# Gate projection as pairs of 64-row matmuls spread over the attention's steps; the depthwise convolution in one lump per block

**Trace summary.** The page is one execution under the profiler, slowest core; times in us unless marked ns, Lnnn a source line. Parts: engine busy times, 40 slices in busy tenths (PEclk is TensorE's granted clock), DMA queues, the critical chain, the costliest instruction groups (busy, mean ns, idle before and its releaser), DMA issues.

```text
span 3665.3 us, 106128 instructions; the slowest of 8 cores (3633.4 to 3665.3 us)
## 1 busy us (share of the span) xinstructions
PE 3334.2 (91%) x41048; PEld 1978.0 (54%) x41048; DVE 1807.0 (49%) x3150; ACT 2148.5 (59%) x3124; POOL 1108.9 (30%) x1253
## 2 busy tenths in 40 slices
PE   7999959999989999899999699649999999998898
PEld 6555436666666666566677344324444444444443
DVE  0655214444444444333343355336676667765665
ACT  1666637777766777677777544235545555553553
POOL 0100012323223132331322277513333333333233
PEclk9999979999999999999999899879999999998899
DMA  8767683334333342632221599722111111111011
GB/s 189 148 143 155 156 165 97 95 93 122 71 87 98 81 133 72 109 82 70 65 58 34 165 308 307 243 99 69 41 42 63 64 52 47 52 53 53 30 58 41
DMA packets 265572, 376.76 MB, mean 103 GB/s; under 512 B 49102, under 2 KB 195370, under 8 KB 263994
## 3 DMA queue, kind: packets, MB, share of 16 engines
q1 hardware_dynamic: 242570, 320.64, 30.8%
q0 software_dynamic: 22512, 49.34, 7.7%
HBM read 287.19 MB, written 134.08 MB: 115 GB/s over the span
## 4 chain that ended last, share of the span: by engine, by line
PE 61%; ACT 12%; issue 9%; POOL 8%; DMA 5%; DVE 4%; SPq 1%; POOLq 0%; ACTq 0%; DVEq 0%
PE pO L1111 10%; PE pD L1749 10%; PE pS L1092 9%; PE pX L1129 8%; POOL actT L1707 6%; ACT PT L1212 6%; PE pM L55 4%; PE pa L55 3%; PE pb L55 3%; ACT ta L1841 2%; ACT ta L1820 2%; PE pX L1140 2%; PE pq L55 2%; PE pv L55 2%; PE pk L55 2%
## 5 line engine op out<-in xcount | busy, mean ns | idle before, releaser
L1212 ACT ACTIVATE PT<-pS 128x1024 bf16<-128x1024 f32 x1152 | 1108.3, 1025 | 433.1 <-PE pS L1092 432.3
L1111 PE MATMUL pO<-Vh,PT 64*128 64x129 bf16 x16384 | 665.6, 220 | 40.2 <-issue 30.7
L1111 PEld LDWEIGHTS pO<-Vh,PT 64*128 64x128 bf16 x16384 | 531.2, 96 | 51.8 <-issue 45.4
L1092 PE MATMUL pS<-qTt,kTh 64*128 64x128 bf16 x8192 | 418.6, 221 | 61.5 <-ACT PT L1212 37.2
L1707 POOL TENSOR_TENSOR actT<-ta,tb 128x510 bf16<-128x510 f32 (+2 forms) x242 | 284.1, 1174 | 483.3 <-ACT ta L1820 394.0
L1749 PE MATMUL pD<-wdn,actT 128*128 128x512 bf16 (+2 forms) x1804 | 401.1, 381 | 4.5 <-POOL actT L1707 4.5
L1903 DVE SCALAR_TENSOR_TENSOR ta<-pa,colsC,ta 128x510 f32<-128x510 f32 (+2 forms) x484 | 339.1, 701 | 108.0 <-ACT ta L1841 81.1
L1092 PEld LDWEIGHTS pS<-qTt,kTh 64*128 64x128 bf16 x8192 | 265.7, 96 | 233.5 <-issue 229.6
L1841 ACT ACTIVATE ta<-pa,colsC 128x510 f32<-128x510 f32 (+2 forms) x242 | 157.1, 649 | 375.9 <-POOL actT L1707 305.4
L1903 DVE SCALAR_TENSOR_TENSOR tb<-pb,colsC,tb 128x510 f32<-128x510 f32 (+2 forms) x484 | 337.6, 698 | 28.7 <-ACT tb L1841 2.0
L1129 PE MATMUL pX<-hTw,wg 128*128 128x512 bf16 x1280 | 339.7, 389 | 2.9 <-issue 1.6
(11 more groups left out here) (185 smaller groups left out, 4680.5 us busy)
## 6 DMA issues: line engine op xcount, KB each, us to landing
xt<-xs SPq DMA_DIRECT2D x40, 512.0 KB, 8.4
g_scr<-gt SPq DMA_DIRECT2D x160, 128.0 KB, 1.9
gr<-g_scr SPq DMA_DIRECT2D x80, 256.0 KB, 7.7
x3t<-xs SPq DMA_DIRECT2D x40, 512.0 KB, 6.6
x_scr<-x1t SPq DMA_DIRECT2D x40, 512.0 KB, 4.6
xh<-x_scr SPq DMA_DIRECT2D x39, 512.0 KB
xc<-gluT_scr SPq DMA_DIRECT2D x128, 135.0 KB, 3.4
wr<-w_ada SPq DMA_DIRECT2D x32, 512.0 KB, 6.7
```

The lines of the kernel that those rows point to most:

```text
L1092: last = T.matmul(b.pS[n % 2][:, a, t * 128:(t + 1) * 128], lhsT=keys(u, nt * ss + t)[a * 64:(a + 1) * 64, :], rhs=b.qTt[u % 4][a * 64:(a ...
L1111: last = T.matmul(b.pO[:, r, a * VW:a * VW + 129], lhsT=b.PT[n % 4][64 * r:64 * r + 64, a * 512 + t * 128:a * 512 + (t + 1) * 128], rhs=va ...
L1212: S.activation(out=b.PT[n % 4][:], in_=b.pS[n % 2][:].rearrange("p a q -> p (a q)"), func=AF.Exp, scale=0.125).then_inc(k.exp_done, 1)
```

**Timings so far.**

- time, median of 3 runs: 3663.18 us (3649.91 to 3735.6)
- profiled execution, its own time: 3666.89 us
- its span on the slowest core: 3665.3 us
- PE / ACT / DVE / POOL busy, whole span: 3334.2 / 2148.5 / 1807.0 / 1108.9 us
- side matmuls of the attention stage, first and last start: 490.6 and 2046.7 us
- gate matmuls (L1129), 1280 of them: busy 339.7 us
- convolution matmuls (L1140), 1536 of them: busy 86.1 us of their own
- granted TensorE clock, 700 to 1100 us: 0.97
- PE and ACT busy, 700 to 1100 us: 368.43 and 289.95 of 400 us

**Task.**

```python
def token_mixer(h, lp, lam, lam_init, ctx_k, ctx_v, rope):
    proj = h @ lp['w_in']                      # 1024 -> 4608 columns
    q, k, v = ...                              # 4 heads of 2 x 64, values of 128
    u = proj[..., 3 * ATTN_W:3 * ATTN_W + 2 * CONV_CH]
    g = proj[..., 3 * ATTN_W + 2 * CONV_CH:]   # the last 2048 columns: the gates
    ...
    o = diff_attention(q, keys, vals, lam)     # softmax(q1 k1) - lam * softmax(q2 k2), times v
    o = rmsnorm(o, lp['w_head_norm']) * (1.0 - lam_init)
    attn_out = o.reshape(B, T, ATTN_W) @ lp['w_attn_proj']
    glu = u[..., :CONV_CH] * jax.nn.sigmoid(u[..., CONV_CH:])
    cv = jax.nn.silu(layernorm(dwconv(glu, lp['w_conv_dw']), lp['conv_ln_g'], lp['conv_ln_b']))   # width 31
    conv_out = cv @ lp['w_conv_proj']
    merged = jax.nn.sigmoid(g[..., :D_MODEL]) * attn_out + jax.nn.sigmoid(g[..., D_MODEL:]) * conv_out
    return merged @ lp['w_out'], k, v
```

**Change tried.** A gate job now makes two gate blocks at once. The contraction over 1024 is cut into 16 chunks of 64 instead of 8 of 128; a part of the job is one pair of matmuls of 64 rows x 512 columns, one on the upper and one on the lower half of the rows, each for its own output block and into its own bank of `pX`. For this the activations stand twice in `hTw`, once in each half of the partitions, in one buffer instead of two, and the gate weights come from the host in their own layout. There are 16 such parts to a job and 80 jobs. A convolution block is one part of 32 matmuls. Side parts are no longer put at fixed steps: every step is credited an amount of time and parts are placed while credit is left. The four convolution blocks of a group stand ahead of its gates. In the first step of a half unit the side work now stands ahead of the weighted sum. Rows of the modulation are made as two halves of 256 columns.

```diff
-SIDE_PARTS = {"stat": 1, "gate": 2, "conv": 2, "outT": 1, "row": 2, "col": 2, "ckT": 2}
+SIDE_PARTS = {"stat": (1, 1.1), "gate": (16, 0.216), "conv": (1, 1.92), "outT": (1, 0.3), "row": (1, 1.0), "col": (1, 1.0)}
 LAG = 12
-
-
-def p2_lumps():
-
-    out = []
-    for u, (_, _, _, ns, _, n0) in enumerate(p2_units()):
-        for sub in range(2):
-            f, half = n0 + sub * (ns // 2), ns // 2
-            out += [f] if half == 1 else [f + 2, f + 4, f + 6, f + 8] if u % 2 == 0 and sub == 0 else [f + 2, f + 5, f + 8]
-    return [n for n in out if n >= 12]
...
     for g in range(NG):
-        for q in range(4):
-            work.append(("conv", g, q))
-            for j in range(4):
-                work.append(("gate", g, 4 * q + j))
-                if q == 0 and j == 1 and g >= 1:
-                    work.append(("stat", g - 1, 0))
-            x = (4 * g + q) // 3 - 1
-            if (4 * g + q) % 3 == 0 and 0 <= x < 8:
-                work.append((mod[x][0], mod[x][1], 0))
-    work.append(("stat", NG - 1, 0))
-    ends = {n + ns - 1 + LAG + 2: u for u, (_, _, _, ns, _, n) in enumerate(p2_units())}
-    lumps = set(p2_lumps())
-    out, pending, cur = [], [], None
+        work += [("conv", g, q) for q in range(4)]
+        for j in range(8):
+            work.append(("gate", g, j))
+            if j == 3:
+                work.append(("stat", g, 0))
+            if j == 6 and 1 <= g < 9:
+                work += [(mod[g - 1][0], mod[g - 1][1], s) for s in range(2 if mod[g - 1][0] == "row" else 1)]
+    units, owner = p2_units(), p2_owner()
+    weight = []
+    for n in range(NSTEP):
+        u, s = owner[n]
+        ns = units[u][3]
+        weight.append(0.0 if n < 16 or n >= NSTEP - 30 else 1.6 if ns == 2 else 1.9 if s % (ns // 2) == 0 else 0.8875)
+    total = sum(SIDE_PARTS[w[0]][0] * SIDE_PARTS[w[0]][1] for w in work) + len(units) * SIDE_PARTS["outT"][1]
+    rate = 1.12 * total / sum(weight)
+    ends = {n + ns - 1 + LAG + 2: u for u, (_, _, _, ns, _, n) in enumerate(units)}
+    out, pending, cur, owed, last = [], [], None, 0.0, [-9, -9]
     for n in range(NSTEP + 16):
+        owed = min(owed + rate * weight[n], 0.6) if n < NSTEP else 9.0
         if n in ends:
             pending.append(ends[n])
-        if n in lumps and (work or cur is not None):
+        while owed > 0 and (cur is not None or pending or work):
             if cur is None:
-                kind, a, b = work.pop(0)
-                cur = [kind, a, b, []]
+                kind, a, b = ("outT", pending[0], 0) if pending else work[0]
+                banks = (0, 1) if kind in ("gate", "row") else (0,) if last[0] <= last[1] else (1,)
+                if n < NSTEP and n < max(last[i] for i in banks) + 2:
+                    break
+                if pending:
+                    pending.pop(0)
+                else:
+                    work.pop(0)
+                cur = [kind, a, b, [], banks]
+            parts, cost = SIDE_PARTS[cur[0]]
             cur[3].append(n)
-            if len(cur[3]) == SIDE_PARTS[cur[0]]:
+            owed -= cost
+            if len(cur[3]) == parts:
                 out.append(tuple(cur))
+                for i in cur[4]:
+                    last[i] = n
                 cur = None
-        if cur is None and (n in lumps or n >= NSTEP - 20):
-            while pending:
-                out.append(("outT", pending.pop(0), 0, [n]))
     assert cur is None and not work and not pending, (cur, len(work), pending)
     return out
+
+
+def side_use(side, m, i):
+
+    return sum(1 for w in side[:m] if i in w[4])
+
+
+def side_mods(side):
+
+    return [m for m, w in enumerate(side) if w[0] == "col" or (w[0] == "row" and w[2] == 1)]
...
-    b.wg = sb("wg", [128, 8, 2048], BF16)
-    b.hTw = [sb(f"hTw{i}", [128, 8, 512], BF16) for i in range(2)]
+    b.wg = sb("wg", [128, 8, 16, 128], BF16)
+    b.hTw = sb("hTw", [128, 16, 512], BF16)
...
-    b.pX = [ps(f"pX{i}", [128, 512], F32) for i in range(2)]
+    b.pX = ps("pX", [128, 2, 512], F32)
...
     def load_h(g, part):
-        if g >= 2 and part == 0:
-            Y.wait_ge(k.side_mm, gates[16 * (g - 1) - 1] + 1)
-        Y.dma_start(out=b.hTw[g % 2][:, 2 * part:2 * part + 2, :],
-                    in_=k.hT_scr[2 * part:2 * part + 2, :, g * 512:g * 512 + 512].rearrange("c p t -> p c t")).then_inc(k.ld_h[g % 2], 16)
+        if g >= 1 and part == 0:
+            Y.wait_ge(k.side_mm, gates[8 * g - 1] + 1)
+        r, q = 64 * (part // 4), part % 4
+        Y.dma_start(out=b.hTw[r:r + 64, 4 * q:4 * q + 4, :].rearrange("p (k h) t -> p k h t", h=2),
+                    in_=k.hT_scr[2 * q:2 * q + 2, :, g * 512:g * 512 + 512].rearrange("k (h p) t -> p k h t", p=64)).then_inc(k.ld_h, 16)
...
-        kind, g, j, steps = side[m]
-        px = b.pX[m % 2]
-        if p == 0 and m >= 2:
-            T.wait_ge(k.side_free[m % 2], m // 2)
+        kind, g, j, steps, banks = side[m]
+        px = b.pX[:, banks[0], :]
+        if p == 0:
+            for i in banks:
+                if side_use(side, m, i) >= 1:
+                    T.wait_ge(k.side_free[i], side_use(side, m, i))
         if kind == "gate":
             if p == 0 and j == 0:
-                T.wait_ge(k.ld_h[g % 2], 64 * (g // 2 + 1))
-            if p == 0 and g == 0 and j % 4 == 0:
-                T.wait_ge(k.ld_w[j // 4], 32)
-            for kk in range(4 * p, 4 * p + 4):
-                last = T.matmul(px[:], lhsT=b.wg[:, kk, j * 128:(j + 1) * 128], rhs=b.hTw[g % 2][:, kk, :], start=(kk == 0), stop=(kk == 7))
+                T.wait_ge(k.ld_h, 128 * (g + 1))
+            if p == 0 and g == 0 and j % 2 == 0:
+                T.wait_ge(k.ld_w[j // 2], 32)
+            for r in range(2):
+                last = T.matmul(b.pX[:, r, :], lhsT=b.wg[64 * r:64 * r + 64, j, p, :], rhs=b.hTw[64 * r:64 * r + 64, p, :],
+                                start=(p == 0), stop=(p == 15), skip_group_check=True)
         elif kind == "conv":
             x = 4 * g + j
             if p == 0:
                 T.wait_ge(k.ld_xc[x % 2], conv_loads(x))
             if x == 0 and p == 0:
                 T.wait_ge(k.wc_done, 2)
-            segs = p2_conv_segments(g)
-            for q in range(4 * p, 4 * p + 4):
-                for o0, w0, nt, t0 in segs:
+            for q in range(8):
+                for o0, w0, nt, t0 in p2_conv_segments(g):
                     for jj in range(4):
                         last = T.matmul(px[32 * jj:32 * jj + 32, o0:o0 + nt], lhsT=b.Wc[:, q, 4 * j + jj, :],
                                         rhs=b.xc[x % 2][:, jj, w0 + 4 * q:w0 + 4 * q + nt], start=(q == 0 and o0 == 0), stop=(q == 7),
                                         tile_position=(0, 32 * jj), skip_group_check=True)
...
+        first = n < NSTEP and p2_part(*owner[n])[1] == 0
+        if n < NSTEP and not first:
             weighted(n)
         for m in range(len(side)):
             for p in range(len(side[m][3])):
@@ -1188,6 +1199,8 @@
                     if m < 2 and p == 0:
                         T.wait_ge(k.ckT_evac, m + 1)
                     side_part(m, p)
+        if first:
+            weighted(n)
...
             x = gates.index(m)
-            if x >= 4:
-                V.wait_ge(k.st_g[x % 4], 16 * (x // 4))
-            V.tensor_copy(out=b.gt[x % 4][:], in_=px[:]).then_inc(k.side_free[m % 2], 1)
+            for r in range(2):
+                y = 2 * x + r
+                if y >= 4:
+                    V.wait_ge(k.st_g[y % 4], 16 * (y // 4))
+                V.tensor_copy(out=b.gt[y % 4][:], in_=b.pX[:, r, :]).then_inc(k.side_free[r], 1)
...
+        "w_gate": np.ascontiguousarray(f(w_in)[0][:, 2560:].reshape(16, 64, 8, 2, 128).transpose(3, 1, 2, 0, 4)).reshape(128, 8, 16, 128),
```

More of the change, by code:

```diff
@@ L73, in alloc_dram @@
     k.w_norm1 = din("w_norm1", [D])
-    k.w_in = din("w_in", [D, 4608])
+    k.w_in = din("w_in", [D, 2560])
+    k.w_gate = din("w_gate", [128, 8, 16, 128])
     k.lams = [din(n, [64]) for n in ("lambda_q1", "lambda_k1", "lambda_q2", "lambda_k2")]
@@ L808, in p2_gpsimd @@
         G.dma_start(out=b.Vc[:, t, :, 0:128], in_=k.cv[t * 128:(t + 1) * 128, :].rearrange("p (h d) -> p h d", d=128)).then_inc(k.ld_cv, 16)
[L809 removed]
     for i in range(4):
[L811 removed]
+        G.dma_start(out=b.wg[:, 2 * i:2 * i + 2], in_=k.w_gate[:, 2 * i:2 * i + 2]).then_inc(k.ld_w[i], 16)
     units, side = p2_units(), p2_side()
@@ L814, in p2_gpsimd @@
     stats = [m for m, w in enumerate(side) if w[0] == "stat"]
-    mods = [m for m, w in enumerate(side) if w[0] in ("row", "col")]
+    mods = side_mods(side)
     def channel_sums(x):
@@ L820, in channel_sums @@
         m = convs[x]
-        G.wait_ge(k.side_free[m % 2], m // 2 + 1)
+        G.wait_ge(k.side_free[side[m][4][-1]], side_use(side, m + 1, side[m][4][-1]))
         if x == 0:
@@ L893, in p2_gpsimd @@
     conv_end = {side[m][3][-1]: x for x, m in enumerate(convs)}
-    conv_end.update({side[stats[g]][3][-1] + 1: 4 * g + 4 for g in range(NG - 1)})
```

(76 more changed lines are left out.)

3 lines of the change are left out of this document (1 added, 2 removed).

**Effect.** Slower: a run takes 0.81% more time than it did.

The change made the kernel slower by a little: 1.0081 of the time before, with a 95% interval of 1.0048 to 1.0115. The four undisturbed executions of the changed kernel took 3681.88 to 3693.94 us, the three of the kernel before 3649.91 to 3663.4 us.

The account below looks back on a forecast made before the run. Steps bounded by ScalarE's 0.95 us or TensorE's 0.86 to 1.07 us: 1,196 us, plus 60 us convolution and 120 to 150 us kept, about 1,380 us of stage, 175 us less; 3,485 us, range 3,395 to 3,575 us.

Parts of the forecast that it names:

- Pairs of 64-row matmuls run side by side and need no turn of tiles: Attention stage gates: a pair takes about 0.21 us, and the 0.17 us lost turning from 64-row to 128-row tiles goes.
- The rival that the pairs don't overlap: Attention stage gates: each pair costs 0.43 us, 1,280 add 275 us to a then limiting TensorE, for about 3,750 us.
- A step takes about 1.01 us: Attention stage: 0.86 to 1.07 us with one or two pairs, against ScalarE's 0.95 us; 1,184 steps are 1,196 us.
- The forecast's total for steps and convolution: Attention stage after the change: 1,196 us for 1,184 steps and 60 us for 40 convolution lumps.
- ScalarE is no longer held up by lumps: Attention stage: ScalarE, idle 433.1 us ahead of exponentials, no longer sits 0.62 us after each three exponentials.
- The remainder: Attention stage: 182 us of other costs (query block boundaries, start, transposes, clock), of which 120 to 150 us stay.
- the forecast's 3.48 us for each three steps: Attention stage before: three exponentials in 2.86 us, then 0.62 us of idle ScalarE; 1,373 us over 1,184 steps.
- The single buffer of the activations with twice the bytes: Attention stage, smaller risk without a size: hTw carries twice the bytes and must be filled between two groups.
- A lower clock on a denser TensorE: TensorE, smaller risk without a size: its clock falls as its work gets denser.
- The convolution in one lump: Attention stage: 40 convolution lumps of 1.9 us each leave ScalarE idle about 1.5 us each, 60 us in all.

**Why the prediction was wrong.**

The forecast was 3,485 us, 175 us less; measured were about 3,690 us, 0.8% more than before, outside the range and on the other side. TensorE's work in the attention stage and its waits ahead of scores fell by 130 us, and 155 us of other standing came in their place. The main cause of the slower kernel is TensorE's wait for `pO`, the buffer of the weighted sums that VectorE has to empty at the end of each half unit: 19.6 us before, 70.5 us after. With VectorE's second operation on `pO` left out of both kernels they are within 0.2% of each other.

- **Pairs of 64-row matmuls run side by side and need no turn of tiles: right.** Before, a lump of four gate matmuls took 147 ns from the weighted sum to its start, 658 ns inside and 312 ns to the next scores, less the 53 ns that stand there without a lump; 320 of them are 340 us. A pair was forecast at 210 ns and takes 215 (19 inside, 196 to the next), and 1280 are 275 us. TensorE's whole work in the attention stage fell by 66 us. The Trainium skill, page "TensorEngine Tiling (Array Packing)", section "Key Properties", says that changing the tiling mode drains TensorE; the trace agrees: from the weighted sum to the first gate matmul, and from the last one to the next scores, it has 147 and 312 ns where the form changes, and 35 and 196 ns where it doesn't. The rival that the pairs don't overlap, at 430 ns each, fell with the 215 ns.
- **A step takes about 1.01 us, the longer of ScalarE's 0.95 and what TensorE needs with no, one or two pairs: nearly right.** Apart from the first step of each half unit, a step takes 0.91, 0.90 and 1.11 us with no, one and two pairs by the median, and 0.96, 0.95 and 1.19 us by the mean. The forecast's total for steps and convolution was 1,256 us; work and waits ahead of scores are 1,286 us in the trace. That they are so near is partly luck, as the sum had no term for the statistics, the modulation rows and the transposes, and 123 steps hold three pairs, with medians of 1.5 and 1.7 us.
- **ScalarE is no longer held up by lumps: wrong for the most part.** TensorE's waits ahead of scores, mostly for ScalarE, did fall from 107 to 42 us. But ScalarE's idle time, which the forecast's stage had at about 270 us, went from 433 to 427 us, since TensorE is the slower of the two: 1.05 us of work and 0.27 us of standing in each of 1,184 steps, beside 0.95 us for an exponential. With the same pairs in lumps of four at the old places the kernel also took 1.0081 of the time before: the spread form waits less ahead of scores (42 and 61 us) and more ahead of gate matmuls (31 and 7 us).
- **The remainder: "Of the 182 us I keep 120 to 150, as side work now goes ahead of the first weighted sum of a half". This step failed.** The 182 us are what the forecast's 3.48 us for each three steps left of the old stage. The new stage of 1,564 us less the forecast's 1,256 leaves 308 us where 120 to 150 were kept (and the sum of 1,380 us took the low end). In the account by waits, all that isn't work or a wait ahead of scores was 127 us and is 278 us. The remainder was never split: the 0.62 us of ScalarE's idle time in each three steps make 245 of its 433 us, and the other 188 us were not looked at. The largest new part is the wait for `pO`. VectorE takes 0.43 and 0.42 us to empty it, and before, 152 of 159 places between two halves held a lump that hid this. Spread work puts there what its credit allows, from nothing to six pairs: 28 places with nothing wait 1.09 us each. With the side work of a half's first step put back behind the weighted sum the wait rose to 127 us and the kernel to 1.0216 of the time before, so the new place helps, but by half of what was lost. With the second of VectorE's two operations left out, the changed kernel took 0.9990 of the time before instead of 1.0081; the kernel before gained about 9 us from the same cut (3658.7 and 3665.6 us, against a median of 3671.6).
- **The single buffer of the activations with twice the bytes, called a smaller risk: it was there.** Without its loads after the first group the changed kernel's stage was 20 us shorter.
- **"A lower clock on a denser TensorE", called a smaller risk: the clock was there, the reason not.** The time lost in stretches at 1.2 instead of 2.4 GHz rose from 28 to 55 us, but TensorE wasn't denser: from 1500 to 1900 us it was busy for 343.8 us at a granted clock of 0.94, before for 373.0 us at 0.97. Taking the loads away took 9 us of it back. What lowers the clock stays open.
- **The convolution in one lump: priced at 60 us of ScalarE's idle time (1.5 us each): about right in size, but no cost of the one lump.** A step with a whole block takes 2.66 us by the median, 1.7 us over an exponential. Made in two lumps again, the stage was as long (1564.0 and 1564.3 us). What the new order did cost is late input: 29 us of waiting ahead of convolution blocks, on core 5 three quarters of it (22 us) in the stage's first 75 us, where four blocks are now asked for in a row. This was not taken away by a run of its own; with the later loads and the add left out together it was still 13 us.
- **Not foreseen: banks.** A gate job now fills both banks of `pX` and the next one waits until VectorE has copied both; TensorE's waits ahead of gate matmuls went from 2.5 to 31 us. This rests on the trace alone. The Trainium skill, the same page, section "Gotcha 1: PSUM Pressure", says that different row tiles write to different PSUM banks; the two matmuls of a pair do so here, and no run put them into one bank.

With the add, the later loads of activations and most of the convolution's input left out of both kernels, the changed one was the faster, 3610 to 3620 us against 3628 in a single execution. So of the 0.8% (30 us) by which it is slower, the wait for `pO` is the larger part, shown by leaving the add out of both: 5 of the 30 us are left in time, with two executions of the kernel before, and 6 of 19 us in the length of the stage. The activations' loads cost the changed kernel about 20 us, shown by its own run, but how much of their like the kernel before has was not run alone. Of the 205 us between forecast and measurement these two are the parts that runs show; the waits for banks, the late convolution input, the stalls and the clock are read from the trace, and how they would divide if each were taken away stays open.

**What to carry to other kernels.**

A lump of filler work isn't only a disturbance: look at what it stands in front of. Before spreading it, list each wait of the same engine that a lump now hides (here a buffer that another engine must empty, every ninth step) and price it uncovered. And where "other costs" are a remainder of a subtraction, as the 182 us here (the old stage less the forecast's time for its steps), split them by what ends them before forecasting that they will stay.

**What the runs showed of the hardware that wasn't expected.**

TensorE stands still in the middle of groups of matmuls, where the program has no wait at all. In the changed kernel, between the fifth and the sixth matmul of one weighted sum:

```profile
1260.67 0.33 PE L1124 MATMUL pO<-Vh,PT 64*128 64x129 bf16 x5
...
1263.78 0.50 PE L1124 MATMUL pO<-Vh,PT 64*128 64x129 bf16 x11 [2.78 <-issue]
```

Such stalls are 50 us of the stage before and 71 us after. With the kernel's loads cut down (the add, most loads of activations and of the convolution's input left out) they are 35 and 61 us. The trace's packet records hold a packet of 16 KB of the instruction queue in or just ahead of each of the longer ones: on core 5 of the changed kernel TensorE goes on 1.3 to 1.7 us after the end of such a packet in all 19 stalls over 1.5 us (in the one above it ends at 1262.3 us, 1.5 us ahead), and 1.3 to 1.5 us after it in all 12 of the kernel before. I take these stalls to be instructions that come late; no run tested it. More instructions alone hardly explain the rise: the changed kernel has 1,296 more matmuls, each with its weight load, but 266 such packets in the stage against 256.
